# Mixing stage of a two-block network on one core: gate products moved in among the projections, each gate half in PSUM banks of its own, one long reciprocal cut into five

### What does this kernel compute?

```python
def hybrid_mixer(h, w_in, pool_w, pool_b, pool_scale, w_pool_up, conv_w, conv_b,
                 lru_w_a, lru_b_a, lru_w_x, lru_b_x, lru_lambda, w_lru_up, w_out):
    proj = h @ w_in
    ...
    u_pool, u_lru, u_gelu, g_logits = proj[..., :s1], proj[..., s1:s2], proj[..., s2:s3], proj[..., s3:]
    y_pool = pool_mixer(u_pool, pool_w, pool_b, pool_scale) @ w_pool_up
    v = causal_depthwise_conv(u_lru, conv_w, conv_b)
    y_lru = (rg_lru(v, lru_w_a, lru_b_a, lru_w_x, lru_b_x, lru_lambda) * jax.nn.gelu(u_gelu)) @ w_lru_up
    g = jax.nn.sigmoid(g_logits)
    g_pool, g_lru = g[..., :D_MODEL], g[..., D_MODEL:]
    return (g_pool * y_pool + g_lru * y_lru) @ w_out
```

### What does the change do?

It moves the pool products and the gates of the ten heads ahead of the last three projections (`IN_FIRST` = 9 of `IN_UNITS` = 12). The second pair of pool products goes to bank B. The pool half of the gate logits and the pool-up product are gathered in G, U, B and M, a bank for each quarter (`spread`), the lru half and the lru-up product in Y; each of the four banks is drained by itself. ScalarE's and VectorE's programs follow: the tanh of the heads stands between the gelu of unit 9 and that of unit 10; the root stands behind the rounding of unit 20; the pooling stands ahead of the residue of unit 4 instead of unit 5; the reciprocal is cut into five pieces of two heads with the residues of units 14 to 17 between them. The last sum is made half by half, the first half as soon as the last lru-up unit has finished it (`half_done`).

```diff
-        b.book("unit", f"mix_{l}", 12 + 8 + 2 + 5 + 4)
+        b.book("unit", f"mix_{l}", IN_UNITS + 8 + POOL_UNITS + LRU_UNITS + 4)
         b.book("down", f"mix_{l}", 2 + 5 + 4)
-        b.pair(f"in_{l}", 12, own=False)
+        b.pair(f"in_{l}", IN_FIRST, own=False)
+        for bk in "MB":
+            b.own(bk, f"pool_{l}")
         b.pair(f"gates_{l}", LH)
-        b.own("M", f"pool_{l}", 2)
-        for part in ("gp", "gl", "yp", "yl"):
-            b.book("Y", f"{part}_{l}")
+        for f in range(IN_FIRST, IN_UNITS):
+            b.book(pair_bank(f), f"in_{l}_{f}")
+        b.book("Y", f"gl_{l}")
+        b.book("half", f"lru_{l}")
+        for bk in "GUBM":
+            b.book(bk, f"gp_{l}")
+            b.book(bk, f"yp_{l}")
         for bk in "GUBM":
             b.book("own" + bk, f"turned_{l}")
             b.book(bk, f"turned_{l}", 0)
...
+        def spread(j):
+            return bank["GUBM"[j]][:].rearrange("p a s -> p (a s)")
+
...
-                for f in range(12):
+                unit = b.at["unit", f"mix_{l}"]
+
+                def projected(f):
                     bk = pair_bank(f)
-                    wait_done(eng, b.at["unit", f"mix_{l}"] + f)
+                    wait_done(eng, unit + f)
                     if f < 2:
...
                     next_hi()
+
+                for f in range(IN_FIRST):
+                    projected(f)
...
+                projected(IN_FIRST)
                 eng.wait_ge(act_step, LH * (2 * l + 1))
                 eng.wait_ge(soft_c, 1)
                 for hd in range(LH):
...
-                next_hi()
+                for f in range(IN_FIRST + 1, IN_UNITS):
+                    projected(f)
                 eng.wait_ge(act_step, LH * (2 * l + 2))
                 for hd in range(LH):
...
                 last.then_inc(decay_ready, 1)
-                next_hi(2)
-                for part, dst in enumerate((gpool, glru)):
-                    wait_done(eng, b.at["unit", f"mix_{l}"] + 12 + 4 * part + 3)
-                    for j in range(4):
-                        last = eng.activation(quarter(dst, j), quarter(Y, j), ACT.Sigmoid)
-                    last.then_inc(drained["Y"], 1)
-                    if part == 0:
+                for q in range(4):
+                    wait_done(eng, unit + IN_UNITS + q)
+                    next_hi()
+                for j, bk in enumerate("GUBM"):
+                    eng.activation(quarter(gpool, j), spread(j), ACT.Sigmoid).then_inc(drained[bk], 1)
+                for q in range(4):
+                    wait_done(eng, unit + IN_UNITS + 4 + q)
+                    next_hi()
+                    if q == 1:
                         eng.wait_ge(square_ready, l + 1)
                         eng.activation(tl, tl, ACT.Sqrt).then_inc(root_ready, 1)
-                    next_hi(4)
-                next_hi(2 + 5 + 4 - 4 - 1)
+                for j in range(4):
+                    last = eng.activation(quarter(glru, j), quarter(Y, j), ACT.Sigmoid)
+                last.then_inc(drained["Y"], 1)
+                next_hi(POOL_UNITS + LRU_UNITS + 4 - 1)
...
-            def down_matmuls(parts, rows, first, end):
+            def down_matmuls(parts, rows, first, end, to=None, halves=False):
 
                 u = [view_b(p) for p in parts]
                 for t in range(TT):
                     ts = slice(t * P, (t + 1) * P)
                     for half in range(2):
                         hs = slice(half * HALF, (half + 1) * HALF)
+                        o = Y[:, t, hs] if to is None else to(2 * t + half)
                         for c in range(2):
                             hi, lo = rows(c)
-                            last = exact(Y[:, t, hs], (hi[:, ts], lo[:, ts]), [v[:, c, hs] for v in u], first and c == 0,
-                                         end and c == 1)
+                            last = exact(o, (hi[:, ts], lo[:, ts]), [v[:, c, hs] for v in u], first and c == 0, end and c == 1)
+                    if halves and t == 0:
+                        last.then_inc(half_done, 1)
                 last.then_inc(unit_done, 1)
...
-                for f in range(12):
+                for f in range(IN_UNITS):
                     parts = wait_unit(unit + f)
-                    wait_pair_free(eng, f"in_{l}", f)
+                    if f < IN_FIRST:
+                        wait_pair_free(eng, f"in_{l}", f)
+                    else:
+                        wait_free(eng, pair_bank(f), f"in_{l}_{f}")
                     up_matmuls(parts, pair_bank(f), False, 4 * (6 + 3 * l) if f == 0 else None)
-                eng.wait_ge(lru_in, 48 * (l + 1))
-                for f in range(2):
-                    wait_free(eng, "M", f"pool_{l}", f)
-                    eng.wait_ge(pooled_ready, l + 1)
...
-                for part in range(2):
-                    if part:
-                        wait_drained(eng, "Y", f"gp_{l}")
-                    for q in range(4):
-                        down_matmuls(wait_unit(unit + 12 + 4 * part + q), h_rows(q), q == 0, q == 3)
+                    if f == IN_FIRST - 1:
+                        eng.wait_ge(lru_in, 48 * (l + 1))
+                        eng.wait_ge(pooled_ready, l + 1)
+                        for n, bk in enumerate("MB"):
+                            wait_free(eng, bk, f"pool_{l}")
...
+                for bk in "GUBM":
+                    wait_free(eng, bk, f"gp_{l}")
+                for q in range(4):
+                    down_matmuls(wait_unit(unit + 12 + q), h_rows(q), q == 0, q == 3, spread)
+                for q in range(4):
+                    down_matmuls(wait_unit(unit + 16 + q), h_rows(q), q == 0, q == 3)
+                down = b.at["down", f"mix_{l}"]
+                for bk in "GUBM":
+                    wait_free(eng, bk, f"yp_{l}")
+                for q in range(POOL_UNITS):
+                    down_matmuls(wait_unit(unit + 20 + q), split_rows(down + q), q == 0, q == POOL_UNITS - 1, spread)
                 wait_drained(eng, "Y", f"gl_{l}")
-                down = b.at["down", f"mix_{l}"]
-                for q in range(POOL_UNITS):
-                    down_matmuls(wait_unit(unit + 20 + q), split_rows(down + q), q == 0, q == POOL_UNITS - 1)
-                wait_drained(eng, "Y", f"yp_{l}")
                 for q in range(LRU_UNITS):
-                    down_matmuls(wait_unit(unit + 22 + q), split_rows(down + 2 + q), q == 0, q == LRU_UNITS - 1)
+                    down_matmuls(wait_unit(unit + 22 + q), split_rows(down + 2 + q), q == 0, q == LRU_UNITS - 1,
+                                 halves=q == LRU_UNITS - 1)
                 for t in range(TT):
                     eng.wait_ge(sum_ready, TT * l + t + 1)
...
-                wait_drained(eng, "Y", f"yl_{l}")
                 for q in range(4):
                     down_matmuls(wait_unit(unit + 27 + q), split_rows(down + 7 + q), q == 0, q == 3)
                 norm_turn(7 + 3 * l)
...
-                next_lo(2)
+                next_lo()
                 for f in range(2):
                     wait_pair_drained(eng, f"in_{l}", f)
                 src = pl0
...
                 for hd in range(LH):
                     if hd % 2 == 0:
                         wait_pair_drained(eng, f"in_{l}", 2 + hd // 2)
-                        next_lo()
...
                     o.then_inc(conv_ready, 1)
-                next_lo(3)
+                    if hd % 2:
+                        next_lo()
                 unit, down = b.at["unit", f"mix_{l}"], b.at["down", f"mix_{l}"]
-                for f in range(2):
-                    wait_full(eng, "M", f"pool_{l}", f)
+                for n, bk in enumerate("MB"):
+                    wait_full(eng, bk, f"pool_{l}")
...
-                    o.then_inc(drained["M"], 1)
-                    wait_drained(eng, "M", f"pool_{l}", f)
-                    split(mixed[:, 2 * f:2 * f + 2, :], down + f)
+                    o.then_inc(drained[bk], 1)
+                    wait_drained(eng, bk, f"pool_{l}")
+                    split(mixed[:, 2 * n:2 * n + 2, :], down + n)
+                next_lo()
+
+                for hd in range(LH):
+                    wait_pair_drained(eng, f"gates_{l}", hd)
+                link(eng.tensor_tensor(ia, ia, vconv, ALU.mult))
                 next_lo(2)
-
-                eng.wait_ge(decay_ready, l + 1)
-                link(eng.tensor_tensor(ia, ia, vconv, ALU.mult))
+                eng.wait_ge(act_step, LH * (2 * l + 2))
                 link(eng.tensor_scalar(vconv, tl, 1.0, None, ALU.add))
-                next_lo()
-                link(eng.reciprocal(vconv, vconv))
+                for hd in range(0, LH, 2):
+                    s = mark(eng.reciprocal(vconv[:, hd:hd + 2, :], vconv[:, hd:hd + 2, :]))
+                    if hd:
+                        next_lo()
+                eng.wait_ge(dve_step, s)
                 eng.scalar_tensor_tensor(out=tl, in0=tl, scalar=2.0, in1=vconv, op0=ALU.mult, op1=ALU.mult)\
```

(51 more changed lines are left out.)

21 lines of the change are left out of this document (15 added, 6 removed).

### Where does the old version spend its time?

How to read it: one execution, slowest core, us unless ns; L and a number is a source line. 1 busy time by engine, 2 the same in 40 slices (tenths; PEclk the granted TensorE clock), 3 DMA queues, 4 the chain that set the end, 5 groups by cost and what they waited for, 6 DMA issues and landing times.

```text
span 3309.5 us, 42767 instructions
## 1 busy us (share of the span) xinstructions
PE 3097.3 (94%) x17552; PEld 2150.8 (65%) x17552; DVE 1551.7 (47%) x2500; ACT 1050.6 (32%) x1422; POOL 220.3 (7%) x257
## 2 busy tenths in 40 slices
PE   4899999999999889999999998999789999997998
PEld 4787444444444865444444446989679989986897
DVE  5644334444442563232224224557655555558544
ACT  2323222222222552222222223344433343453333
POOL 3000111111110000111111110000000000000000
PEclk9988999999999999999999999999899999998999
DMA  9642878888898435767778995544345555443453
GB/s 266 208 170 110 320 274 346 347 330 318 343 405 348 141 135 221 280 261 274 285 288 328 377 402 169 191 165 166 104 138 179 190 174 189 153 153 127 147 186 106
DMA packets 276656, 770.45 MB, mean 233 GB/s; under 512 B 38418, under 2 KB 189026, under 8 KB 213251
## 3 DMA queue, kind: packets, MB, share of 16 engines
q1 hardware_dynamic: 236016, 715.17, 58.6%
q0 software_dynamic: 28960, 44.86, 3.7%
q10 hardware_dynamic: 11508, 7.98, 0.9%
HBM read 924.08 MB, written 1.05 MB: 280 GB/s over the span
## 4 chain that ended last, share of the span: by engine, by line
PE 86%; DVE 7%; DMA 3%; ACT 3%; issue 1%; DVEq 0%; ACTq 0%; SPq 0%; POOLq 0%
PE G L1303 20%; PE U L1323 6%; PE Y L1102 5%; PE B L1323 5%; PE Y L1103 5%; PE Y L1104 5%; PE G L1102 4%; PE U L1102 4%; PE U L1103 4%; PE U L1104 4%; PE G L1103 4%; PE G L1104 4%; PE Y L1333 2%; PE Y L1334 2%; PE M L1283 2%; PE M L1284 1%
## 5 line engine op out<-in xcount | busy, mean ns | idle before, releaser
L1654 DVE TENSOR_TENSOR part_lo<-ring,part_hi 128x2048 fp32r<-128x2048 f32 x240 | 549.2, 2291 | 478.0 <-ACT part_hi L817 476.2
L1303 PE MATMUL G<-wide,gathered 128*64 128x512 f32 x2368 | 680.9, 595 | 0.1
L817 ACT ACTIVATE part_hi<-ring 128x2048 fp32r<-128x2048 f32 x240 | 458.8, 1913 | 503.5 <-PE Y L1104 353.8
L1303 PEld LDWEIGHTS G<-wide,gathered 128*64 128x64 f32 x2368 | 207.5, 137 | 257.8 <-issue 257.8
L1303 PE MATMUL G<-arena,gathered 128*64 128x512 f32 x704 | 312.3, 595 | 0.3 <-DMA arena<-in_moe_w_up_dram 0.3
L1102 PE MATMUL U<-h_hi,part_hi 128*128 128x256 f32 x1024 | 290.9, 284 | 11.8 <-DVE part_lo L1654 11.8
L1102 PE MATMUL G<-h_hi,part_hi 128*128 128x256 f32 x1024 | 293.1, 286 | 1.2 <-DVE h_lo L1685 1.2
L1103 PE MATMUL G<-h_lo,part_hi 128*128 128x256 f32 x1024 | 291.2, 284 | 0.0
L1104 PE MATMUL G<-h_hi,part_lo 128*128 128x256 f32 x1024 | 291.1, 284 | 0.0
L1103 PE MATMUL U<-h_lo,part_hi 128*128 128x256 f32 x1024 | 290.7, 284 | 0.0
L1104 PE MATMUL U<-h_hi,part_lo 128*128 128x256 f32 x1024 | 290.6, 284 | 0.0
(11 more groups left out here) (388 smaller groups left out, 5396.5 us busy)
## 6 DMA issues: line engine op xcount, KB each, us to landing
ring<-in_ffn_w_up_dram SPq DMA_DIRECT2D x88, 1024.0 KB, 5.3
arena<-in_moe_w_down_dram SPq DMA_DIRECT2D x86, 1024.0 KB
wide<-in_moe_w_gate_dram SPq DMA_DIRECT2D x84, 1024.0 KB
wide<-in_moe_w_up_dram SPq DMA_DIRECT2D x84, 1024.0 KB
arena<-in_moe_w_gate_dram SPq DMA_DIRECT2D x44, 1024.0 KB
arena<-in_moe_w_up_dram SPq DMA_DIRECT2D x44, 1024.0 KB
ring<-in_ffn_w_down_dram SPq DMA_DIRECT2D x44, 1024.0 KB, 4.8
wide<-in_moe_w_down_dram SPq DMA_DIRECT2D x42, 1024.0 KB
```

The costliest lines, as they stand in the source:

```text
L817: eng.activation(part_hi[:, n % SPLIT, :], ring[:, slot, :], ACT.Copy).then_inc(hi_ready, 1)
L1303: last = mm(bank["G"][rows], lhsT=gathered[p // 2 % 2][:, k, at:at + SLOTS], rhs=units[tile][:, :, k, :], start=(k == 0), stop=(k == K - 1 ...
L1654: eng.tensor_tensor(part_lo[:, n % SPLIT, :], ring[:, slot, :], part_hi[:, n % SPLIT, :].bitcast(F32), ALU.subtract).then_inc(lo_ready, 1)
```

### How fast was the old version?

| | us |
|---|---|
| median of 3 runs (lowest, highest) | 3306.85 (3303.76, 3312.97) |
| the profiled execution, its own time | 3311.0 |
| its span, first to last instruction | 3309.5 |
| busy in it: TensorE / VectorE / ScalarE | 3097.3 / 1551.7 / 1050.6 |

### What did the forecast say?

In the mixing stage TensorE's six longest stops, 28.4 us, were taken as the bound. 20.2 + 2.35 = 22.55 us a layer, 45.1 for both, from median 3306.85 gave 3262; own range 3256 to 3268, with near rivals 3251 to 3274.

### What happened to the run time?

Run time went down by 1.6%.

| | before | after |
|---|---|---|
| median, 4 runs each, us | 3309.91 | 3256.55 |
| span of the profiled execution, us | 3309.5 | 3254.5 |
| mean granted TensorE clock | 0.970 | 0.976 |
| first layer, from update to update of x, us | 240.11 | 213.69 |
| second layer, the same, us | 240.52 | 213.71 |

The ratio is 0.984, with an interval of 0.981 to 0.987: faster by 1.6%, 53.4 us. The last two rows of the table are the measure for the rest of this text. They go from one update of the residual x by VectorE (L1715 before, L1744 after), the last step ahead of the mixing stage, to the next, the first step behind it. In a second profile of the changed kernel they are 213.70 and 213.69, while the span moved by 3.7 us. Rows of a timeline (start, duration, engine, line, operation, output<-input, number, idle time before): of before, then of after.

What follows compares the result with a forecast made beforehand.

Steps and rivals of the forecast that it cites:

- Products 0 to 8: First projections of the mixing stage: keep their times, with 1.4 us of cover for the residue of unit 4.
- Pool products and gates: Moved ahead of units 9 to 11: unit 12 was to start at 2316.85 instead of 2320.2 us.
- The stop for M: TensorE's 4.9 us wait for the bank of the pool products: goes, because pool results lie in M and B.
- The two table loads: ScalarE, gelu to tanh and back: two loads of 1.28 us assumed, bounds none or two.
- The pieces: VectorE's reciprocal in five, 3.3 us each; with a residue 5.6 us against 5.46 of a product.
- The root: In ScalarE's queue behind the rounding of unit 20: a new TensorE stop of 5.6 us, lo(19) ending at 2362.3.
- second Y stop: TensorE's second 5.4 us wait for sigmoids to empty Y: goes, with Y emptied by 2375.6.
- stop for the gated pool half: TensorE's 2.6 us wait: goes, as the gated pool half is multiplied beside product 23.
- The end: After product 26: 7.4 us become 5.05, 2.35 won; the four last units keep 24.6 us.
- the first rival: Clock stays up at the end of the stage: 2 x 2.8 us more, 3256, without table loads 3254; chance 0.16.
- the bound over units 13 to 17: Rival: VectorE sets the pace there, pieces cost 4.3 instead of 3.3, 5 us a layer: 3272; chance 0.16.
- fall in the gates: Slower rival: the clock falls there and units 9 to 18 run at 1.2 GHz: 3373; chance 0.03.

Runs made afterwards that it cites:

- the last experiment: Both pool pairs in bank M again, against the changed kernel: median 3259.45 us, ratio 0.984, layers 214.58 and 215.01 us.

### Why was the prediction right, point by point?

**Products 0 to 8** kept their times. The residue of unit 4 ends at 2252.4, on the prediction's clock 2254.2, as forecast; no stop at unit 4.

**Pool products and gates.** The last gate's drain holds up unit 9 by 1.02 us (forecast: under 1), and unit 12 starts at 2315.16, on the prediction's clock 2316.93 (forecast 2316.85, though 2298.55 and 17.3 make 2315.85 and not the 2316.0 that it went on from). The stop for M is gone, as forecast, but not for the reason given: the prediction put it down to bank B, which the last experiment prices at 0.9 us. Its time came out right because the stop is gone either way.

**The two table loads** are the first mis-sized term. The prediction took the upper of its two bounds, from gelu to sigmoid as the nearest row; the trace has no load between gelu and tanh on either side. The residue of unit 14 was in time, and the stop of about 1 us ahead of product 14 did not come. **The pieces** came out at 3.335 us (bounds 3.23 and 3.36), but a residue beside them takes 2.23, and each of the two starts some 0.1 us before the listed end of the one ahead, so the pitch, from one residue to the next, is 5.40 instead of 5.6 us and lies under the product's 5.44. Unit 19 therefore starts at 2360.83 on the prediction's clock and not at 2362.3: 1.5 us, of which the loads are about 1.1 as measured; the rest is put down to the pitch.

**The root.** The new stop is 5.56 us (forecast 5.6), in unit 19, released by the residue behind the root: right in place, length and cause. The prediction said that the low clock behind it hardly matters because VectorE sets product 21 anyway; in the trace the residue of unit 21 is indeed done only some 0.1 us ahead of product 21. The experiment shows what that leaves out: VectorE's chain itself begins at the root. With the root earlier the stop, its clock and the chain's delay go together. The second Y stop and the stop for the gated pool half are gone, as forecast; unit 22 starts at 2377.86, or 2379.63 on the prediction's clock, 1.5 ahead of 2381.1.

**The end.** From the end of product 26 to unit 27 it takes 4.9 us (forecast 5.05). The four last units are the second mis-sized term: from the first matmul of unit 27 to the update they take 22.71 us where before they took 24.80. The prediction kept the clock drop of before because the same transposes and two idle times stand there; the shorter idle times mostly leave the clock alone. That is the first rival. The two terms, 1.5 and 2.1 us, are 3.6 of the 3.9 that the first layer gained beyond the forecast; the other 0.3 lies between units 22 and 27. The prediction gave 3256 for the clock alone and 3254 for the clock without the loads, which is what the rows show: 3306.85 less the 53.2 of both layers is 3253.6, and the measured median of 3256.55 (runs from 3251.95 to 3261.12) lies 2.9 above it. So the outcome is that of a rival, which had a chance of 0.16 (3256, or 3254 without the loads). That the median still lies inside the forecast's own range, half a us above its lower end, is luck: both mis-sized terms made the kernel faster, and the runs spread over 9 us.

**The other rivals.** VectorE did not become the bound over units 13 to 17, but by little: its pitch of 5.40 us has 0.04 us of slack against the product's 5.44. The clock did not fall in the gates: 1.00 from 2282.6 to 2297 and on to the root's stop. The Trainium skill's rule on which that rival could lean (TensorE: Matmul & The Clock Gate, A second HAM failure mode: psum-queue depth-cycling) did not show in these gates, where TensorE's stops for a bank are 1.7 us in all, the longest 1.3.

**What stays open:** why 13 ends of the stage kept the clock and five lost it behind stops of the same length. Nothing in the rows tells them apart for certain. And the new order of VectorE's residues, which every kernel with the change keeps, was not undone alone.

### What carries over to other kernels?

When a long instruction is cut up so that others can pass, look at once at the next single thing in the chain, here a root that stood behind a rounding in ScalarE's queue: it took over as the longest stop, and one move of two lines gave over a quarter of the whole change again. A long stop costs its length plus the clock behind it: the stop of 5.56 us was worth 7.45. When a stop shrinks to about 1.5 us the clock can come back with it, but in 5 of 18 cases it did not: that part is a chance, not a gain to count on. Undoing the parts one by one gave 39.8, 21.8, 10.8, 8.5 and 2.2 us, 83 together for a change of 53: the parts hold each other up, and none of these prices can be read as its share. The stop for M shows it in small: it stays away without the move, and without the second bank it is 1.8 us instead of 4.9.

### What did the runs show of the hardware?

Gelu (tanh form) and tanh follow each other in ScalarE with no table load, and tanh follows sigmoid with none; gelu to sigmoid and back, any of them to exp, and any change to or from the root bring one of 1.28 us. A reciprocal of 128x512 takes 3.335 us and one of 128x2560 16.145: almost wholly by elements, so cutting costs 0.5 us in five pieces. Behind the stops of 5.4 us and more that are shown here TensorE's next matmuls ran at 1.2 GHz (0.79 or 0.80 us instead of 0.4 to 0.5); behind 3.12 us they did, behind 3.64 they did not. Behind the 3.83 us of the kernel before the first transposes still ran at 2.4 GHz (0.49 us for two, where the low clock has 0.69) and unit 27 at 1.2 (0.76 us). Behind 1.46 and 0.93 us unit 27 ran at 1.2 GHz in five of 18 cases.
